# Six steps of a VectorE scan put at other places, and the copies of its states at other places of ScalarE's list

## The diff under test

One scan step runs between VectorE's partial norm of V and its wait for ScalarE's root, one behind the norm, and four between the two halves of U. ScalarE's copies start at GA's unit 3 instead of 9, and the last, 30 and 31, stand among GB's units, ahead of the evacuation for block 1, instead of behind it.

```diff
         def ga_stage(l):
             for n, (m, ti) in enumerate(half_units("GA")):
-                if n >= 9 and n % 3 == 0:
-                    state_copy(l, n // 3 - 3)
+                if n >= 3 and n % 3 == 0:
+                    state_copy(l, n // 3 - 1)
...
         def gb_half(l, half):
             for n, (m, ti) in enumerate(half_units("GB")[20 * half:20 * half + 20]):
-                if n % 2 and n + 20 * half < 39:
-                    state_copy(l, 11 + 10 * half + n // 2)
+                if n % 2 and (half == 0 or n > 1):
+                    state_copy(l, 13 + 9 * half + n // 2)
...
             kernel_evac(l, 1)
-            state_copy(l, 30)
-            state_copy(l, 31)
             s5_out(l)
...
-        def v_finish(l):
+        def v_finish(l, chain):
             e.wait_ge(act_done, act_done.at(("vq", l, 1, 16)))
             tt(vrs[:], vss[:, 0, :], vss[:, 1, :], ALU.add)
             last()
             done(h.tensor_scalar(out=vrs[:], in0=vrs[:], scalar1=1.0 / 1024.0, scalar2=EPS, op0=ALU.mult, op1=ALU.add), ("vm", l))
+            advance(chain, 1)
             e.wait_ge(act_done, act_done.at(("vr", l)))
...
-            v_finish(l)
+            v_finish(l, chain)
+            advance(chain, 1)
             u_half(l, 0, chain)
             mod_due()
+            advance(chain, 4)
             u_half(l, 1, chain)
```

## What the kernel has to compute

```python
proj = h @ p['w_in'][l]
pu, pv, ps, pga, pgb = jnp.split(proj, [...], axis=-1)
u = jax.nn.gelu(pu)
v = rmsnorm(jax.nn.gelu(pv), p['g_v'][l])
mixed = causal_chunk_mix(v..., p['w_spatial'][l], p['b_spatial'][l])
y_a = u * mixed
# branch B: h_t = a_bar * h_(t-1) + b_bar x_t (complex), y = Re(C h) + D x
_, hs = lax.associative_scan(_ssm_combine, (a_full, bu), axis=1)
z = jax.nn.gelu(y)
y_b = z * jax.nn.sigmoid(z @ w_glu + b_glu)
merged = jax.nn.sigmoid(pga) * y_a + jax.nn.sigmoid(pgb) * y_b
x = x + gt1 * (merged @ p['w_out'][l])
# then a squared-ReLU MLP with its own residual
```

## Baseline

| | |
|---|---|
| median of 3 runs | 2055.62 us (2055.32 to 2055.7) |
| the profiled execution | 2054.78 us, span 2053.2 us on its slowest core |
| PE busy | 1926.4 us (94%) |
| DVE busy | 1233.3 us (60%) |
| ACT busy | 922.7 us (45%) |
| chain that ended last | PE 75%, DVE 13%, issue 6%; of it DVE sb_arena L1267 8% |
| scan products, 128x1024 and smaller (L1267) | x152, mean 997 ns |
| scan sum of states and products (L1267) | x124, mean 692 ns |
| scan combination, 128x448 and 128x512 forms (L1267) | x160, mean 563 ns |

### Profiler output for the unedited kernel

The page is one execution under the profiler, slowest core; times in us unless marked ns, Lnnn a source line. Parts: engine busy times, 40 slices in busy tenths (PEclk is TensorE's granted clock), DMA queues, the critical chain, the costliest instruction groups (busy, mean ns, idle before and its releaser), DMA issues.

```text
span 2053.2 us, 38289 instructions; the slowest of 8 cores (2039.0 to 2053.2 us)
## 1 busy us (share of the span) xinstructions
PE 1926.4 (94%) x13577; PEld 1063.7 (52%) x13608; DVE 1233.3 (60%) x2671; ACT 922.7 (45%) x1871; POOL 156.0 (8%) x203
## 2 busy tenths in 40 slices
PE   1687999999999999999999899998999999999997
PEld 0244445554555555555555544554555555555554
DVE  6877888962664475576462588885366324343457
ACT  3865743454466334334066584445437530302113
POOL 1001101001000111011000100100000000000000
PEclk9889999999999999999999999999999999999998
DMA  9734544317541566776446321201753142222114
GB/s 182 165 102 95 66 60 57 63 56 145 91 112 27 84 107 120 124 134 112 74 144 163 55 43 22 42 26 59 153 123 82 21 63 42 42 41 37 27 21 166
DMA packets 156459, 171.87 MB, mean 84 GB/s; under 512 B 7728, under 2 KB 151216, under 8 KB 156144
## 3 DMA queue, kind: packets, MB, share of 16 engines
q0 software_dynamic: 91728, 99.40, 31.9%
q1 hardware_dynamic: 33184, 51.76, 7.9%
q10 hardware_dynamic: 31360, 18.26, 3.4%
HBM read 225.32 MB, written 32.96 MB: 126 GB/s over the span
## 4 chain that ended last, share of the span: by engine, by line
PE 75%; DVE 13%; issue 6%; ACT 3%; DMA 3%; DVEq 0%; POOL 0%; ACTq 0%; POOLq 0%; SPq 0%
PE ps L346 55%; PE ps L347 8%; DVE sb_arena L1267 8%; PE ps L494 3%; PE ps L565 3%; PE ps L587 2%; PE ps L474 2%; DVE sb_bB L1267 1%; DMA sb_wts<-w_ada 1%; PE ps L368 1%; DMA sb_wts<-w_in 1%; PE ps L357 1%; ACT sb_hb L1004 1%; DVE sb_bB L1502 1%; ACT sb_arena L669 0%
## 5 line engine op out<-in xcount | busy, mean ns | idle before, releaser
L346 PE MATMUL ps<-sb_hb,sb_wts 128*128 128x416 bf16 (+2 forms) x4461 | 902.0, 342 | 30.2 <-DVE sb_bA L1360 13.8
L346 PEld LDWEIGHTS ps<-sb_hb,sb_wts 128*128 128x128 bf16 x4480 | 432.2, 99 | 382.0 <-issue 50.3
L1334 DVE SCALAR_TENSOR_TENSOR sb_x<-ps,sb_mod,sb_x 128x416 f32<-128x416 f32 (+1 forms) x400 | 248.2, 642 | 161.4 <-PE ps L347 160.6
L346 PE MATMUL ps<-sb_bA,sb_wts 128*128 128x416 bf16 (+1 forms) x1680 | 332.3, 338 | 1.3 <-ACT sb_bA L1155 1.3
L346 PE MATMUL ps<-sb_bB,sb_wts 128*128 128x416 bf16 (+1 forms) x1680 | 332.3, 338 | 0.9 <-DVE sb_x L1334 0.9
L1039 ACT ACTIVATE sb_tb<-ps 128x416 bf16<-128x416 f32 (+1 forms) x320 | 157.1, 514 | 340.4 <-PE ps L347 320.7
L346 PEld LDWEIGHTS ps<-sb_bB,sb_wts 128*128 128x128 bf16 x1680 | 164.2, 98 | 129.6 <-issue 1.2
L346 PEld LDWEIGHTS ps<-sb_bA,sb_wts 128*128 128x128 bf16 x1680 | 163.8, 98 | 129.1 <-issue 1.5
L347 PE MATMUL ps<-sb_hb,sb_wts 128*128 128x416 bf16 (+3 forms) x640 | 218.1, 341 | 0.1
L1004 ACT ACTIVATE sb_hb<-sb_x 128x416 bf16<-128x416 f32 (+1 forms) x200 | 95.5, 535 | 173.4 <-DVE sb_x L1334 153.1
L1267 DVE TENSOR_TENSOR sb_arena<-sb_arena,sb_s5c 128x1024 f32<-128x1024 f32 (+2 forms) x152 | 150.3, 997 | 14.7 <-DVE sb_arena L1267 0.5
(11 more groups left out here) (158 smaller groups left out, 1740.8 us busy)
## 6 DMA issues: line engine op xcount, KB each, us to landing
sb_wts<-w_ff POOLq DMA_DIRECT2D x64, 512.0 KB, 8.5
sb_wts<-w_ada POOLq DMA_DIRECT2D x48, 512.0 KB, 10.2
sb_wts<-w_in POOLq DMA_DIRECT2D x40, 512.0 KB, 10.1
sb_x<-xT SPq DMA_DIRECT2D x8, 1664.0 KB, 18.8
sb_wts<-tctab POOLq DMA_DIRECT2D x16, 640.0 KB, 4.2
xs<-sb_x SPq DMA_DIRECT2D x4, 1664.0 KB, 6.2
sb_x<-xs SPq DMA_DIRECT2D x4, 1664.0 KB, 18.9
yT<-sb_x SPq DMA_DIRECT2D x4, 1664.0 KB, 6.2
```

Of the source, the lines that this page charges most:

```text
L346: h.matmul(bank[:, 0:tn], lhsT=wts[:, s, k, 128 * mm:128 * mm + 128], rhs=bufk(src, k, t0, tn), start=(k == 0), stop=False)
L1334: done(h.scalar_tensor_tensor(out=x[:, m, 0:hc], in0=p[:, 0:hc], scalar=mod[:, gate + m, 0:1], in1=x[:, m, 0:hc], op0=ALU.mult, op1=ALU.ad ...
```

## On the chip

Change in run time: +0.29%.

The changed kernel takes 2062.64 us, the kernel before 2055.32 us (medians of seven runs each); the ratio is 1.0029, 95% interval 1.0018 to 1.0040. The change makes the kernel slower. The time lies above the forecast range (2049.3 to 2055.2 us), on the side to which 0.12 was given. The profiled execution after took 2064.1 us, with a span of 2062.4 us on its slowest core.

What follows compares the result with a forecast made beforehand. At the end of both layers' gate projections the kernel was taken as bound by VectorE's scan and ScalarE's state copies. Gains of 0.8 us (first layer) and 2.8 us (second) sum to 3.6 us, giving 2052.0 us, range 2049.3 to 2055.2 us.

Steps and rivals of the forecast that it cites:

- the side to which 0.12 was given: Whole kernel: the outcome slower by over 0.2%, chance 0.12; faster by over 0.2% had 0.40, within 0.2% had 0.48.
- the six steps fit into the waits: Around U: about 5.5 us of scan steps fit VectorE's waits, except about 1 us over in the second layer.
- the scan ends about 5 us earlier: End of the gate projections, both layers: with six steps moved into waits, VectorE's scan should end about 5 us earlier.
- 1.9 us at most: First layer, end of the gate projections: at most 1.9 us of TensorE's waits (1.24 and 0.69 us) regained.
- 2.8 us in the second: Second layer, end of the gate projections: 2.0 us of the diagonal's wait plus half of the 1.68 us regained.
- the slow matmuls behind the longer one: Second layer, behind the 4.02 us wait: fourteen matmuls take 4.65 instead of 2.97 us; half of the 1.68 us regained.
- TensorE was to lose about 1 us among U's units: First layer: six long carry steps among U's units, ScalarE's buffers run out, about 1 us lost, leaving 0.8 us gain.
- the strongest way to the other side: Both layers: crowded U half stalls TensorE, two losses of 3 to 4 us against 2 regained, 2060 us; slower had 0.12.

## Afterwards

### Why the forecast was wrong

The change moves six steps of VectorE's scan into waits around U and starts ScalarE's copies of the states two states further ahead. The kernel became slower, 2062.64 us against 2055.32 us, ratio 1.0029 (1.0018 to 1.0040); 2052.0 us were forecast, with a range of 2049.3 to 2055.2 us.

The main cause: by the six steps run ahead, the six carry steps between blocks (1.5 us of small dependent operations each) come up while TensorE is in U's second half, where VectorE also has to free four buffers for it. TensorE's waits for U's results rise from 7.3 to 16.5 us, and the stage of V and U becomes 3.3 us longer in the first layer and 3.0 us in the second (median of the cores). In the second layer TensorE then runs for three units at 1.2 GHz (seven matmuls in 2.6 us instead of 1.4 us); in the first it was slowed as much before the change. With the carry steps emptied (the carry isn't computed then) the changed kernel took 2040.17 us beside 2053.84 us before, and the waits fell to 3.7 us; the same cut in the kernel before gave 2047.22 us and left the waits at 7.1 us, so it is the place of the steps that counts. With the six steps moved and six fewer run in U's second half, so that the carry steps stayed where they were, the kernel took 2049.87 us beside 2053.84 us, with waits of 3.8 us. In the second layer one carry step also runs into a memset on GpSimd, which is told below.

Point by point:

- That the six steps fit into the waits was right. In the first layer 1.35 us of the 4.86 us wait between U's halves was left. The run with the six steps moved and the carry steps at their old places confirms that they cost nothing; it is faster by 0.29% (0.9971, 0.9949 to 0.9992).
- That the scan ends about 5 us earlier was right in direction. From the start of V the last state came 7.2 us earlier in the first layer and 6.0 us in the second, but some 3.6 us of that is only that VectorE's diagonal for block 1, with the wait ahead of it, now stands behind the last state. The forecast didn't count that, so the size came near in part by luck.
- At the end of GB 1.9 us at most were to be regained in the first layer and 2.8 us in the second. The waits there (1.93 and 4.02 us) and the slow matmuls behind the longer one vanished completely, more than was forecast. But the stages from U to the S5 output became only 1.0 us shorter in the first layer and no shorter in the second (125.4 us both times): TensorE came late from U and then paid for waits and slow units at GA's start. The diagonal for which it had waited came no earlier (258.4 us after the start of V in the first layer, 255.9 us before); TensorE came to it later.
- TensorE was to lose about 1 us among U's units in the first layer, and no loss was counted in the second: this is the step that failed. The waits for U's results in and just behind U's second half rose by 3.9 us (2.0 to 5.9) in the first layer and by 5.4 us (1.5 to 6.9) in the second, where slow units came on top. The forecast saw that the carry steps would fall there, and guessed the price instead of adding it up. The trace before had the terms: a pair of units of 512 and 16 columns took VectorE 4.67 us with two carry steps (4.93 us after) and 3.53 us with two regular steps, and TensorE 2.4 us. So each such pair costs more than 1 us extra on an engine that was already the slower one there.
- Two losses of 3 to 4 us in U against 2 us regained, 2060 us in all, was named as the strongest way to the other side. It is near to what happened: losses of 3.3 and 3.0 us against 1.0 us regained. That so little was regained in the second layer is the doing of a memset on GpSimd (below), which the forecast didn't have.

One part of the second layer's loss isn't only the density of the steps. A carry step's copy there takes 3.27 us instead of 0.23 us, and ends with GpSimd's memset of 128x4096, while U's buffers wait. The timeline of VectorE after, second layer, and below it that of GpSimd:

```profile
1297.99 3.27 DVE L1437 COPY sb_arena<-sb_arena 128x64 f32<-128x64 f32 x1
```

```profile
1297.67 3.51 POOL L1742 MEMSET sb_aux<- 128x4096 bf16 x1 [38.52 <-PE ps L515]
```

With the memset moved behind GB's second weight load the copy took 0.23 us, a wait of 2.53 us and one slow unit of TensorE went, the second layer's stage behind U became 3.3 us shorter, and the kernel took 2056.36 us beside 2054.61 us (1.0008, 0.9996 to 1.0019). In the first layer the same copy took 3.28 us too, but TensorE's waits there stayed as they were when it was short again. With the memset away the second layer takes as long as before the change (256.5 us from V to the S5 output, 256.3 us before): what the carry steps cost in its U, the end of GB gives back. The loss of the first layer stays (263.6 us against 260.6 us). By these stages the memset is 2.1 us of the 5.3 us lost. By the total it would be more, 5.6 us of 7.3 us, but the interval of that run reaches from 0.8 us faster to 3.9 us slower than before, so the split stays open. The waits for U's results stay in any case (13.7 us against 7.3 us before). The copy meets the memset in the kernel before too (3.02 us in the first layer, 2.20 us in the second); there no wait of TensorE for U's results stands behind it. How much of the loss is the waits and how much the lower clock behind them no run separated.

### What to carry to other kernels

Work that is woven into another stage by counting steps shifts as a whole when some of it is done earlier: look up which steps then meet which units, and add up the engine's time for each unit with its step, against the pace of the engine that it feeds. An idle stretch is a good place for steps, but the steps behind them should keep their places where they are long and the stage is tight; here that, with ScalarE's copies at their old places too, turned 0.29% lost into 0.29% gained. And a wait that vanishes at the end of a stage is a gain only when the stage got shorter.

### What the runs showed of the hardware

A VectorE copy of 128x64 in f32 (SBUF to SBUF), which takes 0.23 us, lasted 3.02 to 3.28 us when it began just after a GpSimd memset that takes 3.5 us, and ended with it; with the memset elsewhere it took 0.23 us. A copy that began 1.40 us into the memset took 2.20 us. In the kernel with the six steps moved and the carry steps at their old places, it took 4.56 us in the first layer: it began at 316.63 us, when GpSimd was issuing DMAs (316.11 to 317.59 us), and ended with the memset behind them (317.57 to 321.11 us); no run separates what held it up before the memset. VectorE's operations on two tensors ran beside the same memset at their usual time. The timeline of VectorE before, second layer, where the memset ran from 1289.26 to 1292.77 us:

```profile
1289.40 0.42 DVE L1267 TENSOR_TENSOR sb_bB<-sb_bB,sb_tb 128x512 bf16<-128x512 bf16 x1
...
1290.66 2.20 DVE L1427 COPY sb_arena<-sb_arena 128x64 f32<-128x64 f32 x1
```

The Trainium skill, page "SBUF — State Buffer", section "Who interferes with whom", says that VectorE in a mode that uses both of its port pairs (which a copy can enter) and GpSimd exclude each other for the whole instruction, and that an operation on two SBUF inputs contends only with a GpSimd instruction that reads SBUF. The traces agree with both: 3.27 us against 0.23 us for the copy, and 0.42 us, as elsewhere, for the operation on two tensors. In which mode the copy ran they don't show.
